# Experts' rows moved by indirect DMA through DRAM instead of by one-hot products on TensorE

**Profiler page.** One profiled execution on the slowest core, in us unless ns is written; L12 is line 12 of the kernel. 1 busy time (PEld: TensorE's weight loads), 2 busy tenths in 40 slices (PEclk: granted clock), 3 DMA queues, 4 the chain that ended last, 5 costly groups with the idle time before them and its releaser, 6 DMA issues.

```text
span 1578.4 us, 23206 instructions
## 1 busy us (share of the span) xinstructions
PE 1497.0 (95%) x9119; PEld 1217.8 (77%) x9119; DVE 1069.4 (68%) x1142; ACT 840.6 (53%) x832; POOL 49.5 (3%) x43
## 2 busy tenths in 40 slices
PE   5999889999998998888999999999999999999997
PEld 4987667999998987667777777777777777777775
DVE  4565532544434655533788988889888898888986
ACT  3444312434333453311576776767767677676774
POOL 1104000000000112000000000000000000000000
PEclk9998859999999998759899999999999999999998
DMA  8430002755425430004697989979899798997992
GB/s 253 147 134 1 2 1 86 232 164 185 160 73 171 151 104 1 1 1 176 247 358 264 382 330 350 392 283 384 327 350 390 283 386 335 341 389 284 388 352 107
DMA packets 190524, 353.85 MB, mean 224 GB/s; under 512 B 6936, under 2 KB 81008, under 8 KB 190336
## 3 DMA queue, kind: packets, MB, share of 16 engines
q1 hardware_dynamic: 188640, 352.65, 61.9%
q10 hardware_dynamic: 1568, 0.34, 0.1%
q0 software_dynamic: 256, 0.01, 0.0%
HBM read 351.92 MB, written 1.05 MB: 224 GB/s over the span
## 4 chain that ended last, share of the span: by engine, by line
PE 88%; DVE 7%; ACT 3%; issue 1%; DMA 1%; SPq 0%; DVEq 0%; ACTq 0%
PE ps L1752 67%; PE ps L1393 7%; PE ps L1474 2%; PE ps L1885 1%; PE ps L1934 1%; PE ps L1438 1%; PE ps L1404 1%; PE ps L1700 1%; DVE hnT L886 1%; ACT wp_hi L580 1%; ACT arena L705 1%; PE ps L1483 1%; DMA arena<-in_x 1%; PE ps L1583 1%; PE ps L1717 1%
## 5 line engine op out<-in xcount | busy, mean ns | idle before, releaser
L1170 DVE TENSOR_TENSOR w_lo<-ring_small,w_hi 128x2048 fp32r<-128x2048 f32 x191 | 435.9, 2290 | 137.4 <-ACT w_hi L729 137.4
L729 ACT ACTIVATE w_hi<-ring_small 128x2048 fp32r<-128x2048 f32 x191 | 365.1, 1916 | 176.2 <-PE ps L1752 176.2
L1752 PE MATMUL ps<-w_hi,xm_hi 128*96 128x512 f32 (+1 forms) x768 | 290.5, 378 | 0.7 <-DVE w_lo L1170 0.7
L1752 PE MATMUL ps<-w_hi,xm_lo 128*96 128x512 f32 (+1 forms) x768 | 288.6, 376 | 0.0
L1752 PE MATMUL ps<-w_lo,xm_hi 128*96 128x512 f32 (+1 forms) x768 | 287.1, 374 | 0.0
L1170 DVE TENSOR_TENSOR w_lo<-arena,w_hi 128x2048 fp32r<-128x2048 f32 x109 | 249.6, 2290 | 46.8 <-ACT w_hi L729 45.8
L729 ACT ACTIVATE w_hi<-arena 128x2048 fp32r<-128x2048 f32 x109 | 209.7, 1923 | 115.3 <-PE ps L1752 115.3
L1752 PEld LDWEIGHTS ps<-w_hi,xm_lo 128*96 128x96 f32 x768 | 124.2, 162 | 44.7
L1752 PEld LDWEIGHTS ps<-w_lo,xm_hi 128*96 128x96 f32 x768 | 124.5, 162 | 42.4
L1752 PEld LDWEIGHTS ps<-w_hi,xm_hi 128*96 128x96 f32 x768 | 124.4, 162 | 42.2 <-issue 1.1
L1752 PE MATMUL ps<-w_hi,hm_hi 128*96 128x512 f32 x352 | 139.5, 396 | 0.0
(11 more groups left out here) (265 smaller groups left out, 2228.4 us busy)
## 6 DMA issues: line engine op xcount, KB each, us to landing
ring_small<-in_moe_w_gate SPq DMA_DIRECT2D x58, 1024.0 KB, 8.4
ring_small<-in_moe_w_up SPq DMA_DIRECT2D x57, 1024.0 KB, 7.3
ring_small<-in_moe_w_down SPq DMA_DIRECT2D x48, 1024.0 KB, 7.7
arena<-in_moe_w_down SPq DMA_DIRECT2D x40, 1024.0 KB, 8.8
arena<-in_moe_w_gate SPq DMA_DIRECT2D x32, 1024.0 KB, 10.7
arena<-in_moe_w_up SPq DMA_DIRECT2D x32, 1024.0 KB, 10.5
ring_small<-in_w_in SPq DMA_DIRECT2D x24, 1024.0 KB, 5.4
ring_small<-in_ffn_w_gate SPq DMA_DIRECT2D x11, 1024.0 KB, 5.2
```

The lines of the kernel that those rows point to most:

```text
L729: act.activation(w_hi[:, g % PARTS, :], slot(slot_no), ACT.Copy).then_inc(S.hi_ready, 1)
L1170: dve.tensor_tensor(w_lo[:, g % PARTS, :], slot(slot_no), w_hi[:, g % PARTS, :], ALU.subtract).then_inc(S.lo_ready, 1)
L1752: ins = mm(out, lhs[a], rhs[b], start=first and k == 0, stop=last and k == 2)
```

**Starting point.**

| | before |
|---|---|
| median of the three runs | 1579.62 us |
| the profiled execution's own time | 1580.18 us |
| its span, first to last instruction | 1578.4 us |
| PE busy in the span | 1497.0 us (95%) |
| DVE, ACT, POOL busy | 1069.4 (68%), 840.6 (53%), 49.5 us (3%) |
| one item, from one one_hot to the next (834.30 to 933.87) | 99.57 us |
| read from DRAM | 351.92 MB |

**Reference program.**

```python
D_MODEL, SEQ, D_FF, N_EXPERTS, TOP_K = 1024, 256, 2816, 8, 2

def swiglu(t, w_gate, w_up, w_down):
    return (jax.nn.silu(t @ w_gate) * (t @ w_up)) @ w_down

def moe_swiglu(xt, router_w, w_gate, w_up, w_down):
    logits = (xt @ router_w).astype(jnp.float32)
    top_logit, top_idx = lax.top_k(logits, TOP_K)
    gates = jax.nn.softmax(top_logit, axis=-1)
    # token-expert pairs are grouped by expert into blocks of rows
    ...
    def expert_block(args):
        xb, e = args
        return swiglu(xb, w_gate[e], w_up[e], w_down[e])
    y_rows = lax.map(expert_block, (x_rows, block_expert)).reshape(P, D)
    return jax.ops.segment_sum(y_rows * row_gate[:, None], row_tok, num_segments=T + 1)[:T]

# in the second layer: h = h + moe_swiglu(rms_norm(h), ...)
```

**Change tried.** Instead of multiplying by one-hot tables, rows are moved by number. Before the loop POOL stores the tokens' normed rows to a DRAM tensor `hn_rows` and their rows of `h` to a DRAM tensor `acc`, which also has 96 spare rows. For that PE transposes `h` to tokens once, ahead of the router. In the loop, `slots` on PE multiplies `oneh` by three columns (the gates, the tokens' numbers less 256, and ones) and adds two tiny products; from the three sums for each slot DVE works out the slot's row number, in `next_slots`, which for an empty slot is a spare row. POOL issues an indirect DMA that reads 96 rows of `hn_rows` into `xg` (numbers past 255 are skipped); PE turns `xg` with 8 transposes. At an item's end ACT writes the result times the gate to `yTok`, and POOL issues an indirect DMA that adds its 96 rows to rows of `acc`. DVE keeps two copies of the row numbers and the gates, `idx_next` and `idx_cur`, and moves one to the other at piece 4 (`CUR_AT`), when the adding DMA of the item before has landed. At the end SP copies `acc` to the output. Scatter, turn_slots, `ohT`, `y_lo` and the transposes at the end are gone.

```diff
-ONEHOT_AT, GATHER_AT, SLOTS_AT = GATE_UP - 1, GATE_UP + 4, GATE_END[1]
+CUR_AT, ONEHOT_AT, SLOTS_AT, NEXT_AT, GATHER_AT = 4, 6, 8, 10, GATE_UP + 4
+ROWS_IN, ACC_IN = 32, 48
...
# SP, after the loop
-            for i, (t0, n) in enumerate(OUT_TILES):
...
-                sp.dma_start(out[0, t0 - META:t0 - META + n, :], hnTok[0:n, i, :]).then_inc(S.out_stored, 16)
+            sp.wait_ge(S.acc_in, n_items * 16 + ACC_IN)
+            sp.dma_start(out[0], acc[0:SEQ, :]).then_inc(S.out_stored, 16)
...
# POOL
+            pool.memset(xg[:], 0.0).then_inc(S.xg_zero, 1)
...
+            pool.dma_start(acc[SEQ:SEQ + CAP, :], xg[:]).then_inc(S.acc_in, 16)
+            for i in range(NT):
+                pool.wait_ge(S.htok_ready, 2 * i + 2)
+                pool.dma_start(acc[P * i:P * i + P, :], yTok[:, i, :]).then_inc(S.acc_in, 16)
+            for i in range(NT):
+                pool.wait_ge(S.hntok_ready, 2 * i + 2)
+                pool.dma_start(hn_rows[P * i:P * i + P, :], hnTok[:, i, :]).then_inc(S.xg_in, 16)
...
+            with pool.Fori(0, n_items) as i:
+
+                pool.wait_ge(S.xg_in, i * 16 + ROWS_IN)
+                pool.wait_ge(S.gather_mm, 2 * i + 2)
+                pool.wait_ge(S.next_ready, 2 * i + 4)
+                pool.wait_ge(S.turn_taken, 2 * i + 1)
+                pool.tensor_tensor(turns[:], epsT[0:1, 0:1], epsT[0:1, 1:2], ALU.add).then_inc(S.turn_taken, 1)
+                pool.indirect_dma_start(xg[:], None, hn_rows[:], bass.IndirectOffsetOnAxis(idx_next[:], 0),
+                                        bounds_check=SEQ - 1, oob_is_err=False).then_inc(S.xg_in, 16)
+                pool.wait_ge(S.acc_in, i * 16 + ACC_IN)
+                pool.wait_ge(S.cur_ready, 2 * i + 2)
+                pool.wait_ge(S.y_ready, 2 * i + 2)
+                pool.wait_ge(S.turn_taken, 2 * i + 2)
+                pool.tensor_tensor(turns[:], epsT[0:1, 0:1], epsT[0:1, 1:2], ALU.add).then_inc(S.turn_taken, 1)
+                pool.indirect_dma_start(acc[:], bass.IndirectOffsetOnAxis(idx_cur[:], 0), yTok[0:CAP, 0, :], None,
+                                        compute_op=ALU.add).then_inc(S.acc_in, 16)
...
# ACT, before the loop and at an item's end
+                    for k in range(2 * NT):
+                        act.wait_ge(S.htok_mm, k + 1)
+                        act.activation(yTok[:, k // 2, 512 * (k % 2):512 * (k % 2) + 512], ps[:, k, :],
+                                       ACT.Copy).then_inc(S.htok_ready, 1)
                     item_high(0, 0)
...
+                        act.wait_ge(S.cur_ready, 2 * i + 2)
                         act.wait_ge(S.parts_used, i * FFNN + 2 * FFNN)
                         for z in range(2):
-                            act.activation(y_hi[0:CAP, 512 * z:512 * z + 512], ps[0:CAP, 6 + z, :], ACT.Copy,
-                                           scale=gslot[0:CAP, :]).then_inc(S.y_hi_ready, 1)
+                            act.activation(yTok[0:CAP, 0, 512 * z:512 * z + 512], ps[0:CAP, 6 + z, :], ACT.Copy,
+                                           scale=gate_cur[0:CAP, :]).then_inc(S.y_ready, 1)
...
# DVE
+            def next_slots(i):
+
+                dve.wait_ge(S.slot_mm, i + 1)
+                dve.tensor_copy(gate_next[0:CAP, :], ps[0:CAP, 7, 0:1]).then_inc(S.next_ready, 1)
+                dve.tensor_copy(counts[0:CAP, :], ps[0:CAP, 7, 1:3]).then_inc(S.slot_counts, 1)
+                dve.wait_ge(S.slot_counts, i + 1)
+                dve.scalar_tensor_tensor(out=row_next[0:CAP, :], in0=counts[0:CAP, 1:2], scalar=slot_minus[0:CAP, :],
+                                         in1=counts[0:CAP, 0:1], op0=ALU.mult, op1=ALU.add).then_inc(S.slot_rows, 1)
+                dve.wait_ge(S.slot_rows, i + 1)
+                dve.tensor_copy(idx_next[:], row_next[0:CAP, :]).then_inc(S.next_ready, 1)
...
-            for z in (y_hi, y_lo):
-                dve.memset(z[0:CAP, :].bitcast(F32), 0.0)
-            dve.memset(ohT[0:CAP, :].bitcast(F32), 0.0).then_inc(S.y_lo_ready, 2)
...
                 for j in range(FFNN):
-                    if j == 2:
-                        scattered(i, 0)
-                    if j == 4:
-                        scattered(i, 2)
...
+                    if j == CUR_AT:
+                        dve.wait_ge(S.acc_in, i * 16 + ACC_IN)
+                        dve.wait_ge(S.next_ready, 2 * i + 2)
+                        dve.tensor_copy(idx_cur[:], idx_next[:]).then_inc(S.cur_ready, 1)
+                        dve.tensor_copy(gate_cur[0:CAP, :], gate_next[0:CAP, :]).then_inc(S.cur_ready, 1)
                     if j == ONEHOT_AT:
+                        dve.wait_ge(S.slot_mm, i + 1)
                         one_hot(i + 1)
+                    if j == NEXT_AT:
+                        dve.wait_ge(S.xg_in, i * 16 + ROWS_IN)
+                        next_slots(i + 1)
...
# PE, in the loop
-            def turn_slots():
...
-            def scatter(i, first):
...
+            def gather(i):
+
+                pe.wait_ge(S.xg_in, i * 16 + ROWS_IN)
+                for c in range(DC):
+                    ins = pe.transpose(ps[:, 2 * (c // 4), CAP * (c % 4):CAP * (c % 4) + CAP],
+                                       xg[:, P * c:P * c + P], C.ident[0:CAP, 0:CAP])
+                    if c % 4 == 3:
+                        ins.then_inc(S.gather_mm, 1)
+
+            def slots(i):
+
+                pe.wait_ge(S.oneh_ready, i + 1)
+                group(ps[0:CAP, 7, 0:3], ((oneh[0:n, i, :], gsel[0:n, i, :]) for i, (t0, n) in enumerate(OUT_TILES)),
+                      stop=False, skip_group_check=True)
+                group(ps[0:CAP, 7, 1:2], ((iotaT[0:1, 0:CAP], C.ones[0:1, 0:1]), (C.ones[0:1, 0:CAP], slot_beyond[0:1, :])),
+                      start=False, skip_group_check=True).then_inc(S.slot_mm, 1)
...
                     if j == SLOTS_AT:
-                        pe.wait_ge(S.h_item, 4 * it + 4)
-                        turn_slots()
+                        pe.wait_ge(S.cur_ready, 2 * it + 2)
+                        slots(it + 1)
```

More of the change, by code:

```diff
@@ L130, in constants @@
     iota = np.broadcast_to(np.arange(CAP * -(-SEQ // CAP)), (P, CAP * -(-SEQ // CAP)))
-    parts = [np.asarray(c[n], np.float32) for n in CONSTS] + [cos, sin, reset, iota]
+    numbers = np.stack([-r, r + SEQ, r - SEQ, r + P - SEQ], axis=1)
+    parts = [np.asarray(c[n], np.float32) for n in CONSTS] + [cos, sin, reset, iota, numbers]
     return np.ascontiguousarray(np.concatenate([np.asarray(x, np.float32) for x in parts], axis=1))
@@ L1354, in _ @@
                                           ALU.mult).then_inc(S.mhid_prod, 1)
-                    if j == FFNN - 1:
-                        for z in range(2):
-                            dve.wait_ge(S.y_hi_ready, 2 * i + (z + 1))
-                            dve.scalar_tensor_tensor(out=y_lo[0:CAP, 512 * z:512 * z + 512], in0=ps[0:CAP, 6 + z, :],
-                                                     scalar=gslot[0:CAP, :], in1=y_hi[0:CAP, 512 * z:512 * z + 512],
-                                                     op0=ALU.mult, op1=ALU.subtract).then_inc(S.y_lo_ready, 1)
                     if j + PARTS < FFNN:
@@ L1830, in _ @@
                             ins.then_inc(S.parts_used, 1)
+            pe.wait_ge(S.h_ready, 4 * DC)
+            for k in range(2 * NT):
+                i, half = k // 2, k % 2
+                t0, n = OUT_TILES[i]
+                for c in range(4):
+                    ins = pe.transpose(ps[0:n, k, P * c:P * c + P], hT[:, 4 * half + c, t0:t0 + n], C.ident)
+                ins.then_inc(S.htok_mm, 1)
             pe.wait_ge(S.hn_ready, 4 * DC)
@@ L1865, in gather @@
                         ins.then_inc(S.gather_mm, 1)
-            def turn_slots():
-                for i, (t0, n) in enumerate(OUT_TILES):
-                    ins = pe.transpose(ps[0:CAP, 6, t0 - META:t0 - META + n], oneh[0:n, i, :], C.ident[0:n, 0:n])
-                ins.then_inc(S.oht_mm, 1)
-                group(ps[0:CAP, 7, 0:1], ((oneh[0:n, i, :], gsel[0:n, i, :]) for i, (t0, n) in enumerate(OUT_TILES))
-                      ).then_inc(S.gslot_mm, 1)
-            def scatter(i, first):
-                if first:
-                    pe.wait_ge(S.h_item, 4 * i + 2)
-                else:
-                    pe.wait_ge(S.y_lo_ready, 2 * i + 2)
-                for k in (first, first + 1):
-                    for half in range(2):
-                        c = 2 * k + half
-                        for part, y in enumerate((y_hi, y_lo)):
-                            ins = mm(ps[:, 6 + k % 2, SEQ * half:SEQ * half + SEQ], y[0:CAP, P * c:P * c + P],
-                                     ohT[0:CAP, :], start=part == 0, stop=part == 1)
-                    ins.then_inc(S.scat_mm, 1)
-            gather(0)
+            def gather(i):
[11 more added lines that the diff above has]
+                      start=False, skip_group_check=True).then_inc(S.slot_mm, 1)
+            gather_first()
+            slots(0)
```

87 lines of the change are left out of this document (31 added, 56 removed).

**Outcome.**

| | before | after |
|---|---|---|
| median of the runs | 1580.19 us (4 runs, 1578.63 to 1582.52) | 1542.51 us (4 runs, 1541.00 to 1544.17) |
| span of the profiled execution | 1578.4 us | 1540.6 us |
| one item | 99.57 us | 95.24 us |
| PE's first product for an expert, its last one | 763.61, 1561.28 us | 764.93, 1527.02 us |
| from PE's end to the end of the span | 17.12 us | 13.58 us |

The account below looks back on a forecast made before the run. PE was taken to bound the kernel. From 1580.2 us, -38.1 for PE's work over 8 items, +0.8 slack, -1 head and 0 tail gave 1541.9, 1541 for a median run; forecast's own range 1528 to 1553, with the nearest rival to 1575.

Parts of the forecast that it names:

- What bounds the kernel: Loop over the experts: PE is the engine waited for, so each microsecond of PE work removed comes off the 99.57 us item.
- What PE loses and gains: PE's work per item: 5.94 us removed, 0.66 of gather transposes and 0.52 of slots' products added, net 4.76 us less.
- Can ACT and DVE follow?: Where two items meet, the third piece has no slack, 0.1 us an item; one_hot and next_slots stay hidden.
- The new waits: Waits for the indirect DMAs in the loop: gather covered by 39 us, adding DMA taken at 8 us, within 16.8.
- The DMA rings: Transfers per item: weights 89.3 us plus row traffic 4.2 us fit into the 94.8 us item, by 1.3 us.
- The first rival: Row transfers cost more on the rings than their bytes or land late, lengthening items: about 1565 us; chance 0.17.
- The fourth: Rival: the rings cannot exceed the item's mean 342 GB/s, making items 105.8 us, about 1630 us in all; chance 0.02.
- POOL beside DVE: POOL's DMA issues in the loop could stop DVE's two-input instructions such as `w_lo`; taken at 0 us.
- the second rival: POOL holds DVE while building descriptors, 42 us in all, which eats the gain: about 1583 us; chance 0.06.
- Ahead of the loop: Before the experts: a higher clock for the router's products against 0.6 us of first slots' products; -1 us, -3.5 to +0.6.
- Behind the loop: After PE's end: `y`, adding DMA 8 us, copy 6, issue and end 1.5, 16.8 against 17.1; taken as 0, -7 to +18.

**Why the prediction came out, point by point.**

- **What bounds the kernel** was right, and is shown: PE work put back costs its length (2.88 us an item), PE work taken out returns its length (0.49), and transfers taken out of the loop return nothing.
- **What PE loses and gains** was right but for one term. The slots' products were put at 0.52 us, twice the 0.26 of two; they took 0.68, and 0.1 more in the piece behind them. Taking two out gave 0.49 an item. The row used had one output column and full-height inputs; it did not price products of one row.
- **Can ACT and DVE follow?** The third piece has no slack, as was said. 0.1 us an item was put, 0.13 measured, with the 0.37 us of wait that the trace shows mostly hidden. With the slots this makes the item 95.24, not 94.9. One_hot and next_slots cost nothing, as forecast; no wait of PE names them.
- **The new waits.** The addition was put at 8 us, and landed in 8.4 in the loop (8.41 in the chain of the kernel with the earlier wait). The gather's 12.1 lay outside the 10.7 of the earlier trace rows, far inside its 39 us of cover. The page's sixth part (KB where shown, median us to landing):

```profile
xg<-hn_rows,idx_next POOLq DMA_INDIRECT x8, 12.1
acc<-arena,idx_cur POOLq DMA_INDIRECT x8, 8.4
...
out<-acc SPq DMA_DIRECT2D x1, 5.8
```

- **The DMA rings.** "Fits" was right, "by 1.3 us" too narrow: 4.4. The row traffic is 3.4 us of the rings, not 4.2; the weights 87.5 at most, not 89.3. The first rival thus had the right place, and a threshold three times too near. The fourth falls: 395 GB/s over a whole item, where it needed 342. The Trainium skill's share of about 358 GB/s for a core ("DMA: Bandwidth & Descriptors", Where 436 GB/s comes from) is not the bound of this lone core either; the measured rate decides.
- **POOL beside DVE.** Taken at nothing, and it is nothing for DVE, so the second rival falls: the longest `w_lo` of the changed kernel is 2.296 us, whatever POOL does. But it was weighed from one side only. DVE holds POOL, and the gather's issue grows to 5.19 us, which a POOL with 50 us of idle time an item does not feel. In the tail of the kernel with `y` split it was on the path.
- **Ahead of the loop** missed. The router's products still took 7.00 us; the granted clock around them (a window of the changed kernel, as in the earlier trace rows) stayed by the lower level, 1.2 GHz, and PE's added transposes did not bring it up, although they cut PE's idle time ahead of the router from 4.46 us to 2.73:

```profile
743.00:751.00 8.00, 7.17 (x34) 7.17 (x35) 3.49 (x10) 1.10 (x1) 0.14 (x1) 0.52 1.02 372
```

The slots' first products stand before the first expert piece, as the chain of waits shows, first the changed kernel, then the one before:

```profile
743.84 7.00 PE ps L1414 x32
...
757.62 7.38 PE ps L1414 x40
```

```profile
757.08 6.76 PE ps L1393 x32
```

That is 0.62 us, the 0.6 forecast. In these two profiles it is +1.3 us in all for the -1 forecast, less the 0.96 us by which the first item is shorter. The two seem to belong together: in the run with two slots' products less, PE waits in the first item again. With the spread shown above, the true size is open.
- **Behind the loop** missed too, to the good side: -3.5 us for 0. The 8 us for the addition were the price in a loaded stretch. When the weights have stopped it takes 5.2 from issue to the next engine's step, and copy and end took 6.2 where 7.5 had been put; 0.9 between `y` and the issue had not been counted.
- So the total, 1542.5 for 1541, is better than its parts: the loop saved 35.6 us for the 37.3 forecast, the head lost 1.3 for a gain of 1, and the tail's 3.5 made up for both. That it came so close is in part luck.

**What to carry to other kernels.**

Where one engine is on the path with nothing beside it, an operation moved from it to DMA can pay its full length, as the gather did here, as long as the wait for the landing stands late enough; say at which instruction that wait stands, and price it from there, since four pieces sooner was 14 us here. Price a DMA twice, for the loaded stretch and for the tail (the addition took 8.4 and some 5.2 us), and a wait by what the chain of waits gains when it goes, not by its row. Before removing work from the bound engine, time a kernel that leaves out part of that engine's products: it shows how far the next bound is (here 4.4 us an item).

**What the runs showed of the hardware.**

In these traces an instruction of DVE with two inputs in SBUF that was under way stopped POOL's issue of an indirect DMA: the gather's took 1.92 us beside a `w_lo` of 1.21 and 5.19 beside two of 2.24, the addition's 3.2 beside one and 1.45 without, and a POOL instruction of 0.18 us took 0.98. The other way round, POOL's issue of 1.51 us that started at 862.55 did not stretch the `w_lo` that DVE started at 863.43 (three in 6.72 us). The Trainium skill ("SBUF — State Buffer", Who interferes with whom) says that DVE with two SBUF inputs and a GpSimd instruction that reads SBUF exclude each other, and that the one issued first makes the other wait. The first half agrees with these rows; the second, for the issue of a DMA that DVE meets, does not show here.

Two products with a single row of weights and one column took PE 0.42 us and slowed the piece behind them by 0.09, more than the two of 128 rows that remain (0.26).
